# Modulation products moved from VectorE to ScalarE, and an unrolled gates loop with earlier jobs

### Which function is being tuned?

```python
def modulation(cond, w_mod, b_mod):
    m = jax.nn.silu(cond) @ w_mod + b_mod
    return jnp.split(m, N_MOD, axis=-1)
...
    for l in range(DEPTH):
        sh1, sc1, g1, sh2, sc2, g2, sh3, sc3, g3 = modulation(c[:, None, :], w_mod[l], b_mod[l])
        ch1, cs1, cg1, ch2, cs2, cg2, ch3, cs3, cg3 = modulation(c_ctx[None, None, :], w_mod[l], b_mod[l])
        x = x + 0.5 * g1 * swiglu(modulate(x, nw[0], sh1, sc1), ffn1_up[l], ffn1_down[l])
...
        yx, _ = token_mixer(modulate(x, nw[1], sh2, sc2), True, s_f, s_b, lp)
        x = x + g2 * yx
        x = x + 0.5 * g3 * swiglu(modulate(x, nw[2], sh3, sc3), ffn2_up[l], ffn2_down[l])
    return rmsnorm(x, final_norm_w)
...
# token_mixer
    merged = jax.nn.sigmoid(proj[..., OFF_GP:OFF_GG]) * y_pool + jax.nn.sigmoid(proj[..., OFF_GG:IN_COLS]) * y_gla
    return merged @ lp['w_out'], proj
```

### What does the change do?

A job's chunks 0, 1, 2, 4, 5 and 6 are multiplied by the conditions on ScalarE (`mod_products`, chunk 0 straight into the accumulator), two instructions of 256 columns each; VectorE adds each product of 512 columns in one instruction and keeps the multiply-adds of chunks 3 and 7 (`mod_add`). A job is cut in two halves. The gates loop is unrolled on all engines; its jobs sit at three places of an iteration in layer 0 (eight jobs) and in the first half of an iteration in layer 1 (six jobs). SyncE loads the gates phase in an order of its own, in which the next iteration's two `w_in` units go out between the slabs. A fast down phase takes quarter slabs, and the first up phase of the last FFN begins with one iteration without jobs.

```diff
-GATES_JOBS = DC - 1
+GATES_SPOTS = [[(i, place) for i in range(1, DC - 1) for place in ((0, 1, 2) if i < last else (0, 1))] for last in (5, 0)]
+ACT_KS = (0, 1, 2), (4, 5, 6)
+MOD_STEPS = 9
+MOD_PRODUCTS = 6
...
-            add("up", layer, n, ffn, t, jobs[2 * t], parts=parts,
+            add("up", layer, n, ffn, t, jobs[2 * t], parts=parts, lead=2 if t == 0 and (layer, ffn) in ((0, 0), (1, 1)) else 0,
...
-                add("gates", layer, 2 * DC, parts=parts_of("gates", layer), jobs=GATES_JOBS)
+                add("gates", layer, 2 * DC, parts=parts_of("gates", layer), jobs=len(GATES_SPOTS[layer]) // 2)
...
-            return [(0, 1, False), (1, DC, True)]
+            return [(0, DC, False)]
...
-        j0 = 1 if ph is plan[0] else 0
+        j0 = ph["lead"] // 2
...
+    def halves_at(ph, i, h, place, jobs):
+        if ph["kind"] == "gates":
+            spots = GATES_SPOTS[ph["layer"]]
+            if (i, 2 * h + place) not in spots:
+                return ()
+            q = spots.index((i, 2 * h + place))
+            return ((ph["job"] + q // 2, q % 2),)
+        hosted = 2 * i + h < ph["jobs"] if ph["kind"] == "down" and is_fast(ph) else jobs
+        return ((ph["job"] + 2 * i + h, place),) if hosted else ()
...
-        return 4 if ph["kind"] == "gates" else 2
+        return 4 if ph["kind"] == "gates" or (ph["kind"] == "down" and is_fast(ph)) else 2
...
+    def prod_of(ph, k):
+        n = (None, 0, 1, None, 0, 1, 0)[k]
+        if ph["kind"] == "gates":
+            return mf[:, n, (DC - 1) * NT:(DC - 1) * NT + 4 * P].rearrange("p (c n) -> p c n", c=2)
+        return (prod_fast if is_fast(ph) and ph["kind"] == "up" else prod_down if is_fast(ph) else prod)[:, n]
...
-        return ph["pairs"] if is_fast(ph) else 0
+        return ph["pairs"] if is_fast(ph) or ph["kind"] == "gates" else 0
...
+            def load_slab(ph, job, s):
+                layer = (ph["job"] >= MODJ) * 1
+                n, j = slabs(ph), job - START_JOBS
+                if isinstance(job, int) and job == START_JOBS:
+                    sp.wait_ge(mod_done, START_JOBS)
+                elif ph["kind"] == "gates" and s == 1:
+                    sp.wait_ge(mod_reduced, j)
+                else:
+                    sp.wait_ge(mod_step, MOD_STEPS * j + ((-5, 0) if n == 2 else (-1, 0, 1, 4))[s])
+                sp.dma_start(slab_at(ph, s), wm[layer][:, DC // n * s:DC // n * (s + 1),
+                                                       ds((job - layer * MODJ) * 2 * P, 2 * P)]
+                             ).then_inc(mod_loaded[s % 2], 16)
             def load_mod(ph, job):
-                layer = (ph["job"] >= MODJ) * 1
-                if ph["kind"] == "down":
+                if ph["kind"] == "down" and is_fast(ph):
                     sp.wait_ge(m_ready, m_base(ph["layer"], ph["ffn"], ph["third"] + 1))
-                elif ph["kind"] == "up":
+                else:
                     at_least(sp, w_used, ph["unit"])
-                n = slabs(ph)
-                for s in range(n):
-                    if isinstance(job, int) and job == START_JOBS:
-                        sp.wait_ge(mod_done, START_JOBS)
-                    elif n == 4 and s == 1:
-                        sp.wait_ge(mod_reduced, job - START_JOBS)
-                    else:
-                        sp.wait_ge(mod_step, 2 * DC * (job - START_JOBS) + 2 * DC // n * (s - 1))
-                    sp.dma_start(slab_at(ph, s), wm[layer][:, DC // n * s:DC // n * (s + 1),
-                                                           ds((job - layer * MODJ) * 2 * P, 2 * P)]
-                                 ).then_inc(mod_loaded[s % 2], 16)
+                for s in range(slabs(ph)):
+                    load_slab(ph, job, s)
+            def load_gates(ph, w_in, w_branch):
+                u0, columns = ph["unit"], lambda i: slice(i * P, (i + 1) * P)
+                gate = lambda i, s: load_unit(u0 + 4 * i + s, (u0 + s) % 4,
+                                              w_in[:, :, OFF_GP + s * D + i * P:OFF_GP + s * D + (i + 1) * P], DC)
+                branch = lambda i, s: load_unit(u0 + 4 * i + 2 + s, (u0 + 2 + s) % 4, w_branch[s][:, :, columns(i)], 4)
+                def slabs_of(i, place):
+                    for h, p in (divmod(place, 2),):
+                        for job, half in halves_at(ph, i, h, p, None):
+                            for s in (2 * half, 2 * half + 1):
+                                load_slab(ph, job, s)
+                gate(0, 0)
+                gate(0, 1)
+                for i in range(DC):
+                    branch(i, 0)
+                    branch(i, 1)
+                    slabs_of(i, 0)
+                    if i + 1 < DC:
+                        gate(i + 1, 0)
+                        gate(i + 1, 1)
+                    slabs_of(i, 1)
+                    slabs_of(i, 2)
...
+                if kind == "gates":
+                    load_gates(ph, w_in, (w_pool, w_gla))
+                    continue
...
-                            if hosts(ph, i, h, jobs) and (h or kind != "gates"):
-                                load_mod(ph, job_at(ph, i, h))
+                            for job, _ in halves_at(ph, i, h, 0, jobs):
+                                load_mod(ph, job)
...
+            def mod_products(ph, job, half):
+                n = job - START_JOBS
+                per = DC // slabs(ph)
+                for k in ACT_KS[half]:
+                    act.wait_ge(mod_loaded[k // per % 2], slab_count(ph, job, k // per))
+                    if k == 0:
+                        at_least(act, mod_turned, n)
+                        out = mod_work(ph)[0]
+                    else:
+                        at_least(act, mod_step, MOD_STEPS * n + {1: 0, 2: 0, 4: 1, 5: 2, 6: 7}[k])
+                        out = prod_of(ph, k)
+                    for c in range(2):
+                        ins = nc.scalar.activation(out[:, c, :], slab_at(ph, k // per)[:, k % per, :], ACT.Copy,
+                                                   scale=cond[:, c * DC + k:c * DC + k + 1])
+                    ins.then_inc(mod_prod, 1)
...
+                                for job, half in halves_at(ph, i, h, s - 1, jobs):
+                                    mod_products(ph, job, half)
...
+                                if i == DC - 1:
+                                    act.wait_ge(mod_step, MOD_STEPS * (jobs_before(ph) - START_JOBS))
...
-            def mod_accumulate(ph, job, s):
-                dve.wait_ge(mod_loaded[s % 2], slab_count(ph, job, s))
+            def mod_add(ph, job, half):
+                n, per = job - START_JOBS, DC // slabs(ph)
                 acc, _ = mod_work(ph)
-                per = DC // slabs(ph)
-                for k in range(per * s, per * (s + 1)):
+                step = MOD_STEPS * n + 4 * half
+                def direct(k):
+                    nonlocal step
+                    dve.wait_ge(mod_loaded[k // per % 2], slab_count(ph, job, k // per))
+                    dve.wait_ge(mod_step, step)
                     for c in range(2):
-                        if k == 0:
-                            ins = nc.vector.tensor_scalar(acc[:, c, :], slab_at(ph, s)[:, 0, :],
-                                                          cond[:, c * DC:c * DC + 1], None, ALU.mult)
-                        else:
-                            dve.wait_ge(mod_step, 2 * DC * (job - START_JOBS) + 2 * k - 1 + c)
-                            ins = nc.vector.scalar_tensor_tensor(
-                                out=acc[:, c, :], in0=slab_at(ph, s)[:, k % per, :],
-                                scalar=cond[:, c * DC + k:c * DC + k + 1], in1=acc[:, c, :],
-                                op0=ALU.mult, op1=ALU.add)
-                        ins.then_inc(mod_step, 1)
-            def mod_reduce(ph, job, i, h):
+                        nc.vector.scalar_tensor_tensor(
+                            out=acc[:, c, :], in0=slab_at(ph, k // per)[:, k % per, :],
+                            scalar=cond[:, c * DC + k:c * DC + k + 1], in1=acc[:, c, :],
+                            op0=ALU.mult, op1=ALU.add).then_inc(mod_step, 1)
+                    step += 2
+                if half:
+                    direct(DC - 1)
+                for k in ACT_KS[half][1 - half:]:
+                    dve.wait_ge(mod_prod, MOD_PRODUCTS * n + (1, 2, 3, 0, 4, 5, 6)[k])
+                    if k > 1:
+                        dve.wait_ge(mod_step, step)
+                    nc.vector.tensor_tensor(acc[:], acc[:], prod_of(ph, k), ALU.add).then_inc(mod_step, 1)
+                    step += 1
+                if half == 0:
+                    direct(DC // 2 - 1)
+                else:
+                    mod_reduce(ph, job)
+            def mod_reduce(ph, job):
                 acc, turn = mod_work(ph)
-                dve.wait_ge(mod_step, DC * 2 * (job + 1 - START_JOBS))
+                dve.wait_ge(mod_step, MOD_STEPS * (job + 1 - START_JOBS))
```

(60 more changed lines are left out.)

### What did one profiled run look like?

One profiled execution on the slowest core, in us unless ns is written; L12 is line 12 of the kernel. 1 busy time (PEld: TensorE's weight loads), 2 busy tenths in 40 slices (PEclk: granted clock), 3 DMA queues, 4 the chain that ended last, 5 costly groups with the idle time before them and its releaser, 6 DMA issues.

```text
span 2909.9 us, 41467 instructions
## 1 busy us (share of the span) xinstructions
PE 2838.4 (98%) x15912; PEld 2476.7 (85%) x15912; DVE 1805.5 (62%) x3081; ACT 915.9 (31%) x1403; POOL 248.0 (9%) x257
## 2 busy tenths in 40 slices
PE   7999999999999999999999999999999998999998
PEld 6888888888888888899999889999987776888886
DVE  4676676566355548677675867776657466663334
ACT  4211211243332233242333423233344422422223
POOL 1000000123600020000001100000023400200000
PEclk9999999999999999999999999999999999999999
DMA  7344444322123324224222432322232144343332
GB/s 238 114 119 123 122 132 119 92 73 52 33 62 105 99 76 127 83 59 116 66 66 73 116 95 66 110 57 80 69 77 58 44 123 131 110 138 89 99 94 80
DMA packets 461998, 275.20 MB, mean 95 GB/s; under 512 B 15850, under 2 KB 460052, under 8 KB 461844
## 3 DMA queue, kind: packets, MB, share of 16 engines
q1 hardware_dynamic: 459636, 269.08, 32.8%
q10 hardware_dynamic: 2208, 4.00, 0.4%
HBM read 270.95 MB, written 2.10 MB: 94 GB/s over the span
## 4 chain that ended last, share of the span: by engine, by line
PE 86%; DVE 6%; ACT 3%; issue 3%; DMA 2%; SPq 0%; ACTq 0%; DVEq 0%; POOL 0%; POOLq 0%
PE ps L1571 40%; PE ps L1578 20%; PE ps L1817 11%; PE ps L1824 5%; PE ps L1785 2%; PE ps L1610 2%; ACT whi L1915 1%; PE ps L1790 1%; DMA wraw<-in_w_in 1%; DVE macc L2229 1%; PE ps L964 1%; DVE macc_gates L2229 1%; DVE wlo L2214 1%; DMA wraw<-in_ffn_up 1%; PE ps L944 1%
## 5 line engine op out<-in xcount | busy, mean ns | idle before, releaser
L1571 PE MATMUL ps<-hhi,whi 128*128 128x512 f32 x2112 | 631.3, 359 | 16.9 <-ACT whi L1915 16.9
L1571 PE MATMUL ps<-hlo,whi 128*128 128x512 f32 x2112 | 621.3, 354 | 0.0
L2214 DVE TENSOR_TENSOR wlo<-wraw,whi 128x1024 fp32r<-128x1024 f32 (+2 forms) x323 | 360.7, 1117 | 405.6 <-ACT whi L1915 403.0
L1915 ACT ACTIVATE whi<-wraw 128x1024 fp32r<-128x1024 f32 (+2 forms) x323 | 310.1, 962 | 719.5 <-PE ps L1578 565.6
L1578 PE MATMUL ps<-hhi,wlo 128*128 128x512 f32 x2112 | 437.6, 355 | 0.0
L1571 PEld LDWEIGHTS ps<-hhi,whi 128*128 128x128 f32 x2112 | 346.6, 189 | 81.8 <-ACT whi L1915 22.0
L1571 PEld LDWEIGHTS ps<-hlo,whi 128*128 128x128 f32 x2112 | 346.1, 189 | 57.5 <-issue 0.5
L1578 PEld LDWEIGHTS ps<-hhi,wlo 128*128 128x128 f32 x2112 | 342.5, 188 | 59.2 <-issue 3.2
L2229 DVE SCALAR_TENSOR_TENSOR macc<-modraw,cond,macc 128x256 f32<-128x256 f32 x616 | 252.7, 480 | 0.0
L1571 PE MATMUL ps<-mhi,whi 128*128 128x512 f32 x576 | 177.7, 360 | 7.4 <-DVE mlo L2674 5.8
L1571 PE MATMUL ps<-mlo,whi 128*128 128x512 f32 x576 | 176.0, 358 | 0.0
(11 more groups left out here) (299 smaller groups left out, 4632.6 us busy)
## 6 DMA issues: line engine op xcount, KB each, us to landing
wraw<-in_ffn_up SPq DMA_DIRECT2D x176, 512.0 KB, 5.0
modraw<-in_w_mod SPq DMA_DIRECT2D x88, 512.0 KB, 3.6
wraw<-in_w_in SPq DMA_DIRECT2D x64, 512.0 KB, 4.5
wraw<-in_ffn_down SPq DMA_DIRECT2D x64, 384.0 KB, 4.3
wraw<-in_ffn_down SPq DMA_DIRECT2D x32, 512.0 KB, 4.8
wraw<-in_w_mod SPq DMA_DIRECT2D x56, 256.0 KB, 2.8
first_mod<-in_w_mod SPq DMA_DIRECT2D x8, 1024.0 KB, 12.1
wraw<-in_w_out SPq DMA_DIRECT2D x16, 512.0 KB, 4.5
```

Of the source, the lines that this page charges most:

```text
L1571: nc.tensor.matmul(o, whi[:, slot, k, :], a[:, k * NT + t0:k * NT + t0 + n], start=(k == 0 and a is hi), stop=False)
L1915: nc.scalar.activation(whi[:, slot2, k, n], wraw[:, slot4, k, n], ACT.Copy).then_inc(hi_split, 1)
L2214: nc.vector.tensor_tensor(wlo[:, slot2, k, n], wraw[:, slot4, k, n], whi[:, slot2, k, n].bitcast(F32), ALU.subtract).then_inc(lo_split, 1)
```

### How fast was the old version?

| what | value |
|---|---|
| time, median of 3 runs | 2915.45 us (2912.97 to 2917.54) |
| the profiled execution's own time, and its span | 2911.68 us, 2909.9 us |
| TensorE busy | 2838.4 us (98%) |
| VectorE busy | 1805.5 us (62%) |
| ScalarE busy | 915.9 us (31%) |
| mean granted TensorE clock | 0.994 of full speed |
| 16 DMA engines, mean rate | 95 GB/s |

### Did it help?

The edit cost 0.69% of the run time.

The kernel after took 2935.43 us (2930.08 to 2937.53, four runs) against 2914.21 us for the kernel before (four runs too), a ratio of 1.0069 with a 95% interval of 1.0054 to 1.0085: slower by about 21 us. VectorE's busy time fell from 1805.5 to 1744.2 us, ScalarE's rose from 915.9 to 1229.0 us, and TensorE's share fell from 98% to 97%.

A forecast was written before the change was run, and what follows sets the result against it. TensorE, busy 98% of the span, was taken as the bound, so gains come only where it waits. Layer 1's gates (16 us) plus the output projection and next up phase (about 4) make 20 us: 2895 us, range 2887 to 2910.

The forecast's parts named there:

- Elsewhere jobs are hidden and I expect no change.: Outside layer 1's gates and the late output projection with the up phase behind it, modulation jobs were to change no time.
- The way to be slower: 58 jobs outside layer 1's gates each cost TensorE one 0.69 us addition: 40 us lost, 2935 us; chance of slower 0.05.
- The gain of 20 us: 16 us from layer 1's gates plus about 4 from the late output projection and the up phase behind it: 2895 us.
- 16 were kept: Layer 1's gates: seven iterations give back up to 2.83 us each, 19.8 us, cut to 16 for ScalarE's later products.
- The row of one iteration that the prediction read: Layer 1's gates before: an iteration lasts 19.79 us, while TensorE would need at most 16.96 us.
- The heads of the output projection and of the last FFN: Output projection, starting 4.8 us late behind the merge, and the first up phase behind it: about 4 us gained.
- The load order as the cause of the gates' gain: Layer 1's gates: taking w_in's loads out from behind later slabs ends waits, 12.8 us for w_in among them.
- The prices of the instructions: Per job: a 512-column addition on VectorE 0.69 us, its sum some 5.1 us; twelve products on ScalarE about 5 us.

### Why was the prediction wrong, and where it was right?

The change made the kernel 0.7% slower (2935.43 us against 2914.21 us) because of eight of its 64 modulation jobs, which sit in the two FFNs whose phases the kernel calls fast. Six sit in the two down phases, three in each. There the change halved the slab buffer to make room for the products, so a job's last two slabs wait for VectorE in SyncE's queue, with the next down weights behind them: the same matmuls took 62.63 and 62.52 us instead of 49.11 and 50.22. With only those two slabs put behind the weights the kernel took 2911.80 us. The other two are the first jobs of the two up phases, whose products stand ahead of work that ScalarE had no slack for: 31.21 and 40.39 us instead of 23.44 and 33.58. With only these two jobs left wholly to VectorE the kernel took 2922.04 us. With both repairs it took 2895.48 us, faster than before by 0.56% (2913.10 us in the same series).

Point by point:

- **"Elsewhere jobs are hidden and I expect no change."** This is the step that failed. It reasoned from TensorE being busy in those phases in the profile before, which says that the old jobs were hidden, not how much slack the new ones find. Of the jobs outside layer 1's gates, 36 did cost nothing that can be told from the spread (977.73 us before, 975.91 after for the stretch that holds them, up to 978.63 with a repair); eight cost 40.4 us: TensorE was idle 26.9 us more, and the same matmuls took 13.5 us longer at a granted clock of 0.89 to 0.96.
- **The way to be slower.** The forecast named 58 jobs at one addition of 0.69 us each, 40 us, and 2935 us. The time agrees and the mechanism doesn't: eight jobs lost some 5 us each, six of them in the load queue. Only the two in the up phases lost in a chain ahead of the splits, 7.8 and 6.8 us each and not 0.69. The agreement is luck. A sum that comes out right isn't evidence for its terms.
- **The gain of 20 us.** Its size was about right: the repaired kernel is 17.6 us faster than the kernel before. Its terms were not. Layer 1's gates gave 9.0 us over six iterations, and as much over the seven that the forecast counted (7.5 in the repaired kernel), where 16 were kept: an iteration fell from 19.8 to 18.3 us, not to 16.96 us. In the chain of an iteration (2394 to 2414 us) the second half of a job's products waits for quarter slabs that wait for the first half's sum, one of them for 3.26 us. Of the 9.0 us only 3.3 are shorter waits; 5.7 are the same matmuls at a granted clock of 1.00 instead of 0.96. The row of one iteration that the prediction read, of 19.79 us, shows a granted clock of 0.91, but the prediction speaks of waits alone. The heads of the output projection and of the last FFN, put at 4 us together, gave 5.5 and 5.9 us; the latter's jobs, one iteration later and with products on ScalarE, took 3.8 us back.
- **The load order as the cause of the gates' gain.** The forecast had the wait end because the next w_in units go out ahead of the later slabs. It fell: with these units behind all slabs again, six iterations took 108.74 us against 109.69. Which of the other changes there brought the gain (VectorE's shorter sum, its halves, the jobs' earlier place, the unrolled loop) was not tried and stays open.
- **The prices of the instructions.** They held: an addition of 512 columns took 0.69 us, a product of 256 columns 0.43 us of busy time against an estimate of some 0.42 (5 us for twelve). The Trainium skill ("ScalarE: Activation LUTs", What ACT_TABLE_LOAD costs) gives an activation with immediates 186 ns and 0.833 ns a column, and some 93 ns more for each per-partition operand; for 256 columns with a scale operand that is an estimate of 492 ns, and the trace agrees with 494 ns from start to end, the median of all 768 products.

The code had shown both causes. The wait of a slab in a phase with four of them is on a count inside the same job (1 and 4 steps into it), where a phase with two waits for the job before; and `shift_rows` stands behind `mod_products` in ScalarE's order.

### What carries over to other kernels?

When work moves to an engine with a low busy share, look at its chain in each place that hosts the work: a share of 31% over the whole program held two pairs of units with no slack. A buffer halved to make room turns a load's wait on earlier work into a wait on the work in progress, and in an ordered load queue everything behind it waits too; put urgent weights ahead of such loads. Compare the same instructions stretch by stretch, as a net loss of 21 us here was 40 lost in four places and 18 gained in others, and the repair kept the gain.

### What did the runs show of the hardware?

A wait of TensorE can cost more than its length. After 3.13 us of waiting in the first fast down phase with jobs, the granted clock from 1349.90 to 1356.90 us was 0.57 of full speed, mostly the lower of the two levels, 1.2 GHz. The matmuls of the kernel after from there on:

```profile
1349.93 0.98 PE L1623 MATMUL ps<-mhi_fast,whi 128*128 128x512 f32 x2 [3.13 <-ACT whi L1967]
1350.71 0.84 PE L1623 MATMUL ps<-mlo_fast,whi 128*128 128x512 f32 x2
1351.35 0.84 PE L1623 MATMUL ps<-mhi_fast,whi 128*128 128x512 f32 x2
...
1355.83 0.58 PE L1623 MATMUL ps<-mlo_fast,whi 128*128 128x512 f32 x2
1356.24 0.52 PE L1623 MATMUL ps<-mhi_fast,whi 128*128 128x512 f32 x2
1356.60 0.51 PE L1623 MATMUL ps<-mlo_fast,whi 128*128 128x512 f32 x2
```

A row is a matmul of 512 and one of 256 columns. The rows follow at 0.64 us until 1355.83 us and at 0.36 us from 1356.24 us, so the eight rows from 1350.71 us on lost some 2.2 us more to the clock (8 x 0.28 us). By this estimate the wait of 3.13 us cost some 5.3 us. After one of 4.00 us, up to 1383.71 us, three rows followed at 0.64 us, and after one of 4.90 us, up to 1114.84 us in the up phase, 32 matmuls took 2.55 us longer. A wait of 1.17 us, at 1366.75 us, brought no such rows. The Trainium skill ("TensorE: Matmul & The Clock Gate", Wait — 56ns, not 53.3ns?) puts matmuls at 1.2 GHz at 426.7 ns a start for 512 columns, and so at columns over clock; an estimate by that is 640 ns for the two, and the trace agrees with 0.64 us.

The length of a wait doesn't tell alone whether the clock falls. In layer 1's gates a wait of 2.37 us in the kernel before was followed by matmuls of 512 columns at 0.43 us, at a granted clock of 0.50 from 2374.95 to 2378.36 us; one of 2.40 us in the kernel after by the same at 0.23 us, at 1.00 from 2388.61 to 2392.02 us:

```profile
2375.01 0.79 PE L1571 MATMUL ps<-hhi,whi 128*128 128x512 f32 x1 [2.37 <-ACT whi L1915]
2375.60 0.63 PE L1571 MATMUL ps<-hlo,whi 128*128 128x512 f32 x1
```

```profile
2388.61 0.47 PE L1623 MATMUL ps<-yghi,whi 128*128 128x512 f32 x1 [2.40 <-ACT whi L1967]
2388.92 0.40 PE L1623 MATMUL ps<-yglo,whi 128*128 128x512 f32 x1
```

In the kernel before, three of the six waits of over 1 us in these iterations were followed by a stretch at 0.50; in the kernel after none of six was. What decides it stays open here.
